# Time-strided row tiles of x, and the first input unit's products taken tile by tile as the tiles are turned

## The edit

Row tile t now holds rows t, t+4, t+8, ..., so its 128 columns are exactly row group t of the u units; the evictions write them to the columns `t:512:4` of `xt_hi` and `xt_lo`, which therefore hold the same values in the same places as before. TensorE turns tiles 0 and 1, then runs row group t of unit 0 as soon as tile t is turned and evicted, turning tile t+2 behind it (for t = 2 that is the stream tile); the stream's product follows. The loads are issued in the order x0, x1, unit 0, x2, x3, stream tile, units 1 and 2. ScalarE and VectorE get new orders: both halves of tiles 0 and 1, then unit 0, then the squares and evictions of tile 2, tile 3 and the stream tile in turn, and unit 1 last. The transposes get other PSUM banks, with waits to match.

```diff
--- before.py
+++ after.py
@@ -117,6 +117,16 @@
 OUT_ORDER = [2, 3, 0, 1]
 V_BANK = [0, 2, 3, 4, 5]
+TURN_BANK = [[4, 5, 6, 7], [1, 2, 3, 4], [5, 6, 7, 3], [1, 4, 5, 6]]
+STREAM_TURN = 7
+TURN_AFTER = []
+for _t in range(PT):
+    for _q in range(4):
+        _old = [4 * a + b for a in range(_t) for b in range(4) if TURN_BANK[a][b] == TURN_BANK[_t][_q]]
+        TURN_AFTER.append(_old[-1] + 1 if _old else 0)
+STREAM_AFTER = max(4 * _t + _q + 1 for _t in range(PT) for _q in range(4) if TURN_BANK[_t][_q] == STREAM_TURN)
@@ -543,12 +553,13 @@
             eng.tensor_tensor(now[:, 0], now[:, 0], tmp[:, 0], ALU.subtract)
             return eng.tensor_tensor(now[:, 1], now[:, 1], tmp[:, 1], ALU.add)
-        ACT_PIPE = [("sums", 0), ("root", 0), ("split", 0, 0), ("root", 1), ("split", 0, 1), ("sums", 2), ("root", 2),
-                    ("split", 1, 0), ("sums", 3), ("root", 3), ("split", 1, 1), ("split", 2, 0), ("split", 2, 1),
-                    ("split", 3, 0), ("split", 3, 1), ("unit", 0), ("sums", 4), ("root", 4), ("unit", 1), ("split", 4, 0)]
-        DVE_PIPE = [("root", 0), ("sums", 1), ("root", 1), ("split", 0, 0), ("split", 0, 1), ("root", 2), ("split", 1, 0),
-                    ("root", 3), ("split", 1, 1), ("split", 2, 0), ("split", 2, 1), ("split", 3, 0), ("split", 3, 1),
-                    ("unit", 0), ("root", 4), ("unit", 1), ("split", 4, 0)]
+        ACT_PIPE = [("sums", 0), ("root", 0), ("split", 0, 0), ("root", 1), ("split", 0, 1), ("split", 1, 0),
+                    ("split", 1, 1), ("unit", 0), ("sums", 2), ("root", 2), ("split", 2, 0), ("split", 2, 1),
+                    ("sums", 3), ("root", 3), ("split", 3, 0), ("split", 3, 1), ("sums", 4), ("root", 4),
+                    ("split", 4, 0), ("unit", 1)]
+        DVE_PIPE = [("root", 0), ("sums", 1), ("root", 1), ("split", 0, 0), ("split", 0, 1), ("split", 1, 0),
+                    ("split", 1, 1), ("unit", 0), ("root", 2), ("split", 2, 0), ("split", 2, 1),
+                    ("root", 3), ("split", 3, 0), ("split", 3, 1), ("root", 4), ("split", 4, 0), ("unit", 1)]
         DVE_SQUARES = [1]
         s5_c = {0: a["s5_c_re"], 1: a["s5_c_im"]}
         s5_b = {0: a["s5_b_re"], 1: a["s5_b_im"]}
@@ -591,9 +602,16 @@
             def small(dst, src):
                 sp.dma_start(dst, src).then_inc(small_loaded, 16)
-            for t in range(TT):
-                sp.dma_start(xrow[t][0:ROWS[t], :], x_rows[P * t:P * t + ROWS[t], :]).then_inc(rows_loaded[t], 16)
-            for n in range(RAW1):
+            def row_tile_load(t):
+                rows = x_rows[t:SEQ:PT, :] if t < PT else x_rows[SEQ:T, :]
+                sp.dma_start(xrow[t][0:ROWS[t], :], rows).then_inc(rows_loaded[t], 16)
+            row_tile_load(0)
+            row_tile_load(1)
+            load(0)
+            for t in range(2, TT):
+                row_tile_load(t)
+            for n in range(1, RAW1):
                 load(n)
             small(rows_in[R_CONV:R_CONV + CONV, :], a["w_conv"][0])
             for r, name in ((R_BCONV, "b_conv"), (R_BGLU, "b_glu"), (R_GMH, "g_mh"), (R_S5D, "s5_d")):
@@ -656,16 +674,17 @@
                 pe.wait_ge(diag_ready, t + 1)
                 n = ROWS[t]
                 for q in range(4):
-                    if t >= 2:
-                        pe.wait_ge(tr_lo, 4 * (t - 2) + q + 1)
+                    before = TURN_AFTER[4 * t + q] if t < PT else STREAM_AFTER
+                    if before:
+                        pe.wait_ge(tr_lo, before)
                     for k in range(4):
                         c = 4 * q + k
                         if t < PT:
-                            m = pe.matmul(psum[:, 4 * (t % 2) + q, P * k:P * k + n], xrow[t][:, P * c:P * (c + 1)],
+                            m = pe.matmul(psum[:, TURN_BANK[t][q], P * k:P * k + n], xrow[t][:, P * c:P * (c + 1)],
                                           diag[:, t, :], start=True, stop=True)
                         else:
                             for b in range(2):
-                                m = pe.matmul(psum[64 * b:64 * b + 64, 6, n * c:n * (c + 1)],
+                                m = pe.matmul(psum[64 * b:64 * b + 64, STREAM_TURN, n * c:n * (c + 1)],
                                               xrow[t][0:n, P * c + 64 * b:P * c + 64 * b + 64], diag[0:n, t, 0:n],
                                               start=True, stop=True)
                     if t < PT or q == 3:
@@ -687,8 +706,6 @@
             pe.wait_ge(g_loaded, 16)
             pe.transpose(psum[:, 7, 0:KT], g_rows[:], ident[0:KT, 0:KT]).then_inc(rows_turned, 1)
             pe.wait_ge(chan_ready, 1)
-            for t in range(PT):
-                transpose_rows(t)
             def time_rows(rp, k, t):
@@ -864,8 +881,18 @@
-            pe.wait_ge(tr_lo, 4 * PT)
-            for n in range(U_S5, U_V):
+            transpose_rows(0)
+            transpose_rows(1)
+            for t in range(PT):
+                pe.wait_ge(tr_lo, 4 * (t + 1))
+                for i in range(2):
+                    tile_part(0, i, t, 0, step_rows)
+                if t + 2 < TT:
+                    transpose_rows(t + 2)
+            pe.wait_ge(xs_ready, 2)
+            for i in range(2):
+                part_ends(stream_part(0, i, 0), i)
+            for n in range(U_S5 + 1, U_V):
                 group = min(n // 4, 2)
                 rows, block = (step_rows, 0) if n < U_KQ else (time_rows, 1)
                 for i in range(2):
@@ -877,20 +904,12 @@
                             m.then_inc(row_tile, 1)
                         if t % 2:
                             side_task(n, 2 * i + t // 2)
-                        if (n, i, t) == (0, 0, 1):
-                            transpose_rows(PT)
-                    if n == 0:
-                        continue
                     if n in (4, U_KQ) and i == 0:
                         pe.wait_ge(srow_ready, group)
                     m = stream_part(n, i, block)
                     if n >= U_KQ:
                         m = some_rows(n, i, 0, psum[0:RQ, 7, :], slice(TQ, T))
                     part_ends(m, i)
-                if n == 0:
-                    pe.wait_ge(xs_ready, 2)
-                    for i in range(2):
-                        part_ends(stream_part(n, i, block), i)
                 if n == 1:
                     turn_rows()
                 elif n == 2:
@@ -1256,20 +1275,20 @@
                 if stage == "sums":
                     if t not in DVE_SQUARES:
                         act.wait_ge(rows_loaded[t], 16)
-                        act.activation(junk[t == PT][0:n, :], xrow[t][0:n, :], ACT.Square,
+                        act.activation(junk[t >= 2][0:n, :], xrow[t][0:n, :], ACT.Square,
                                        accum_out=stat[0:n, 0, t:t + 1]).then_inc(ssq_ready, 1)
                 elif stage == "root":
                     act.wait_ge(mean_ready, t + 1)
                     act.activation(stat[0:n, 2, t:t + 1], stat[0:n, 1, t:t + 1], ACT.Sqrt).then_inc(root_ready, 1)
                 elif t == PT:
                     act.wait_ge(tr_done, 4 * PT + 1)
-                    act.activation(xt_hi[:, :, SEQ:], psum[:, 6, 0:KT * DSEQ].rearrange("p (k n) -> p k n", k=KT),
+                    act.activation(xt_hi[:, :, SEQ:], psum[:, STREAM_TURN, 0:KT * DSEQ].rearrange("p (k n) -> p k n", k=KT),
                                    ACT.Copy).then_inc(tr_hi, 1)
                 else:
                     for q in range(2 * part[0], 2 * part[0] + 2):
                         act.wait_ge(tr_done, 4 * t + q + 1)
-                        act.activation(xt_hi[:, 4 * q:4 * q + 4, P * t:P * t + n],
-                                       psum[:, (4 * t + q) % 8, :].rearrange("p (k n) -> p k n", k=4)[:, :, 0:n],
+                        act.activation(xt_hi[:, 4 * q:4 * q + 4, t:SEQ:PT],
+                                       psum[:, TURN_BANK[t][q], :].rearrange("p (k n) -> p k n", k=4),
                                        ACT.Copy).then_inc(tr_hi, 1)
             hi(2)
             act.wait_ge(gate_w_ready, 1)
@@ -1698,7 +1717,7 @@
                                       ALU.mult).then_inc(diag_ready, 1)
                 elif t == PT:
                     dve.wait_ge(tr_hi, 4 * PT + 1)
-                    dve.tensor_tensor(xt_lo[:, :, SEQ:], psum[:, 6, 0:KT * DSEQ].rearrange("p (k n) -> p k n", k=KT),
+                    dve.tensor_tensor(xt_lo[:, :, SEQ:], psum[:, STREAM_TURN, 0:KT * DSEQ].rearrange("p (k n) -> p k n", k=KT),
                                       xt_hi[:, :, SEQ:].bitcast(F32), ALU.subtract).then_inc(tr_lo, 1)
                     dve.wait_ge(tr_lo, 4 * PT + 1)
                     for part, src in enumerate((xt_hi, xt_lo)):
@@ -1707,8 +1726,8 @@
                 else:
                     for q in range(2 * part[0], 2 * part[0] + 2):
                         dve.wait_ge(tr_hi, 4 * t + q + 1)
-                        cols = (slice(None), slice(4 * q, 4 * q + 4), slice(P * t, P * t + n))
```

(3 more changed lines are left out.)

## The program it belongs to

```python
def rmsnorm(x, g):
    xf = x.astype(jnp.float32)
    y = xf * lax.rsqrt(jnp.mean(xf * xf, axis=-1, keepdims=True) + EPS)
    return (y * g.astype(jnp.float32)).astype(x.dtype)

...
    hm = rmsnorm(x, p['g_pre_mix'])
    proj = h @ p['w_in']      # split into q/k, v, output gate, two head gates, and u
...
    mix = jnp.concatenate([out_a, out_b], axis=-1).astype(h.dtype) @ p['w_out']
    x = x + rmsnorm(mix, p['g_post_mix'])
    hf = rmsnorm(x, p['g_pre_ffn'])
    ff = (jax.nn.silu(hf @ p['w_gate']) * (hf @ p['w_up'])) @ p['w_down']
```

## Baseline

| | before |
|---|---|
| median of 3 runs | 955.7 us (954.45 to 956.52) |
| the profiled execution | 959.61 us, span 957.8 us on the slowest core (all: 942.6 to 957.8) |
| TensorE matmul busy | 876.5 us, 92% of the span |
| VectorE busy | 613.8 us, 64% |
| ScalarE busy | 514.4 us, 54% |
| DMA | 204.85 MB, mean 214 GB/s |
| chain that ended last, by engine | PE 50%, DMA 28%, DVE 11%, ACT 5%, issue 4% |

### Its profile

The page is one execution under the profiler, slowest core; times in us unless marked ns, Lnnn a source line. Parts: engine busy times, 40 slices in busy tenths (PEclk is TensorE's granted clock), DMA queues, the critical chain, the costliest instruction groups (busy, mean ns, idle before and its releaser), DMA issues.

```text
span 957.8 us, 12370 instructions; the slowest of 8 cores (942.6 to 957.8 us)
## 1 busy us (share of the span) xinstructions
PE 876.5 (92%) x4954; PEld 611.5 (64%) x4954; DVE 613.8 (64%) x738; ACT 514.4 (54%) x689; POOL 247.8 (26%) x340
## 2 busy tenths in 40 slices
PE   5899999999999899989999999898988988989885
PEld 5799989777777666665567655555555554545553
DVE  3552225343384996708888877777777767777775
ACT  5442413443543424339685766666665656656564
POOL 0005803855497999910100000000000000000001
PEclk9899999999999999999999999999999999999998
DMA  9763431325522777489899999999999999999992
GB/s 235 127 92 46 68 66 51 102 69 111 107 63 54 119 140 139 111 272 298 220 327 313 302 312 319 311 315 318 316 317 312 317 310 308 313 310 312 308 326 100
DMA packets 110907, 204.85 MB, mean 214 GB/s; under 512 B 17021, under 2 KB 19281, under 8 KB 110002
## 3 DMA queue, kind: packets, MB, share of 16 engines
q1 hardware_dynamic: 107878, 199.86, 74.3%
q0 software_dynamic: 800, 3.09, 1.2%
q10 hardware_dynamic: 2172, 1.12, 0.5%
HBM read 202.21 MB, written 1.83 MB: 213 GB/s over the span
## 4 chain that ended last, share of the span: by engine, by line
PE 50%; DMA 28%; DVE 11%; ACT 5%; issue 4%; POOL 0%; POOLq 0%; SPq 0%; ACTq 0%; DVEq 0%
PE psum L709 22%; PE psum L681 12%; DMA raw<-in_w_up 9%; DMA raw<-in_w_gate 8%; DMA raw<-in_w_down 7%; DVE lo L1673 4%; PE psum L720 4%; ACT hi L1241 3%; PE psum L1185 3%; DVE lo L1660 3%; DMA c_old<-in_state_mlstm_c 2%; PE psum L733 2%; PE psum L803 1%; PE psum L792 1%; PE psum L815 1%
## 5 line engine op out<-in xcount | busy, mean ns | idle before, releaser
L1673 DVE TENSOR_TENSOR lo<-raw,hi 128x1024 fp32r<-128x1024 f32 x304 | 357.8, 1221 | 115.0 <-ACT hi L1241 114.8
L1241 ACT ACTIVATE hi<-raw 128x1024 fp32r<-128x1024 f32 x304 | 304.5, 1051 | 164.4 <-issue 107.3
L1660 DVE SCALAR_TENSOR_TENSOR lo<-raw,g_col,hi 128x512 fp32r<-128x512 f32 (+1 forms) x96 | 107.7, 1163 | 104.6 <-ACT hi L1225 59.1
L681 PE MATMUL psum<-hi,ht_hi 128*80 128x512 f32 x352 | 142.5, 405 | 26.8 <-DVE lo L1673 25.8
L709 PE MATMUL psum<-hi,xt_hi 128*128 128x512 f32 x320 | 134.1, 419 | 8.1 <-DVE lo L1660 8.1
L681 PE MATMUL psum<-lo,ht_hi 128*80 128x512 f32 x352 | 138.7, 394 | 0.0
L681 PE MATMUL psum<-hi,ht_lo 128*80 128x512 f32 x352 | 138.6, 394 | 0.0
L709 PE MATMUL psum<-lo,xt_hi 128*128 128x512 f32 x320 | 129.4, 404 | 0.0
L709 PE MATMUL psum<-hi,xt_lo 128*128 128x512 f32 x320 | 129.3, 404 | 0.0
L2280 POOL TENSOR_TENSOR xres<-xres,mix 80x512 f32<-80x512 f32 x3 | 4.2, 1404 | 428.5 <-DVE mix L2092 428.5
L681 PEld LDWEIGHTS psum<-hi,ht_hi 128*80 128x80 f32 x352 | 52.2, 148 | 77.6 <-DVE lo L1673 42.4
(11 more groups left out here) (392 smaller groups left out, 1142.7 us busy)
## 6 DMA issues: line engine op xcount, KB each, us to landing
raw<-in_w_gate SPq DMA_DIRECT2D x44, 1024.0 KB, 17.8
raw<-in_w_up SPq DMA_DIRECT2D x44, 1024.0 KB, 17.9
raw<-in_w_down SPq DMA_DIRECT2D x44, 1024.0 KB, 17.3
raw<-in_w_in SPq DMA_DIRECT2D x64, 512.0 KB, 5.9
raw<-in_w_out SPq DMA_DIRECT2D x16, 1024.0 KB, 19.6
xrow<-in_x_rows SPq DMA_DIRECT2D x4, 1024.0 KB, 12.1
raw<-in_w_glu SPq DMA_DIRECT2D x4, 1024.0 KB, 9.9
xres<-in_x_rows POOLq DMA_DIRECT2D x1, 640.0 KB, 10.7
```

The source lines that it names most:

```text
L681: m = pe.matmul(out, rows[rp][:, k0 + k, cols], w[wp][:, 512 * k:512 * (k + 1)], start=(first and k == 0 and wp == 0 and rp == 0), stop=(l ...
L1241: act.activation(hi_of(n)[:, half], raw_of(n)[:, half], ACT.Copy).then_inc(hi_ready, 1)
L1660: m = dve.scalar_tensor_tensor(out=lo_of(n)[:, cols], in0=raw_of(n)[:, cols], scalar=g_col[:, k:k + 1], in1=hi_of(n)[:, cols].bitcast(F32) ...
L1673: dve.tensor_tensor(lo_of(n)[:, half], raw_of(n)[:, half], hi_of(n)[:, half].bitcast(F32), ALU.subtract).then_inc(lo_ready, 1)
```

## Expected

The prediction took unit 0's end on TensorE as the bound: the 3.4 us wait returns as waits for diagonals, and low clock moves that end from 49.66 to near 50.4 us, 0.7 later. Predicted 956.4 us, range 951.5 to 960.5.

## Measured

The kernel needs nearly the same time, 0.47% more.

| | before | changed |
|---|---|---|
| median of 8 runs | 955.45 us | 959.5 us |
| ratio, 95% interval | | 1.0047 (1.0033 to 1.0061), about 4.5 us |
| the profiled execution | 959.61 us | 959.29 us |
| TensorE matmul busy | 876.5 us | 878.4 us |
| VectorE busy | 613.8 us | 619.1 us |

What follows compares the result with a forecast made beforehand.

Steps and rivals of the forecast that it cites:

- the end of unit 0 is what moves the end of the kernel: First 50 us: TensorE ends unit 0 at 49.66 us before, then runs without a gap, so that instant moves the end.
- the wait ahead of unit 0: TensorE, before unit 0's first product: the 3.4 us wait for hi and lo parts goes, given back as waits for diagonals.
- each tile's cycle: Opening stage, chain through ScalarE: transposes (4.05 us), last eviction, squares and diagonal, some 7.5 us.
- tile 3's diagonal is ready at 33.6 us: Opening stage: one cycle of some 7.5 us after tile 2's diagonal at about 26 us puts it at 33.6 us.
- tile 2's diagonal: Opening stage: ready at about 26 us, after hi of unit 0 to 23 us and squares of tile 2 to 25 us.
- the evictions of tiles 0 and 1: Opening stage: tiles 0 and 1 turned and evicted at about 20.5 us.
- the delay from tile 0's products at the low clock: Unit 0 on TensorE: tile 0's products at 4.73 us would push the chain by about 1.5 us.
- more short gaps mean more low clock: Opening stage, TensorE: low clock slows tile 0's products, pushing the chain by about 1.5 us, later ones perhaps more.
- about 0.7 us slower: Whole kernel: unit 0 ends near 50.4 us, 0.7 later than before, and the rest shifts alike; slower had chance 0.34.
- a time within 0.2% of before: Whole kernel: time within 0.2% of the kernel before, chance 0.38, against faster 0.28 and slower 0.34.
- the case of a low clock through most of the stage: Opening stage: the clock stays low for most of it, each cycle costs 2 us more, giving about 960 us.

## Afterwards

### Why the prediction had the side right and the size wrong

The 4.5 us have one main cause in two parts: costly evictions, and an order that puts them on the path. The evictions of the turned x write one fp32 value in every 16 bytes, which takes ScalarE 1143 ns instead of 597 and VectorE 1090 ns instead of 679 for the same 128x512 block. The new order puts these evictions, followed by the squares of the next tile, on the path of each tile. Each part costs time alone. Strided row tiles and strided writes in the old order made the kernel slower by a factor of 1.0069 (1.0054 to 1.0084). The new order (of loads, transposes and engine work) with writes to adjacent columns, whose later units read their time steps in a permuted order, took 1.0034 of before (1.0021 to 1.0047). With adjacent writes and the squares of the next tile moved ahead of the evictions, the time came to 0.9989 of before (0.9976 to 1.0001), against 1.0051 (1.0031 to 1.0070) for the changed kernel in the same rounds. Which part is the larger is not shown: moving the squares alone, with strided writes, gave 1.0025 (1.0013 to 1.0038), and its interval overlaps that of adjacent writes alone.

Step by step, the times being those of the changed kernel's slowest core:

- That the end of unit 0 is what moves the end of the kernel: right. TensorE idled 9.1 us before and 9.9 us after in the 402 us between unit 0 and the output projection. Unit 1 began 5.1 us later (53.9 against 48.8 us, means of the eight cores), the output projection 5.8 us later, and the time rose by 4.5 us.
- That the wait ahead of unit 0 is removed and given back as TensorE's waits for the diagonal matrices, without which a tile can't be turned: half right. Waits for diagonals came (1.1 and 1.0 us). The wait for unit 0's parts, 3.4 us before, was not removed but became 5.5 us: VectorE makes the low parts of unit 0 only behind the eight remainders of tiles 0 and 1, which now take it 1.0 us each.
- That each tile's cycle (transposes, last eviction, squares of the next tile, its diagonal) is a chain through ScalarE, some 7.5 us long: right in kind and close in size. The diagonals of tile 3 and of the stream tile came 7.8 us apart (39.03 and 46.83 us). In it, 3.9 us are four evictions back to back; the prediction had TensorE's transposes there (4.05 us) and one eviction of ordinary length.
- That tile 3's diagonal is ready at 33.6 us: missed by 5.4 us (39.03 us), and this is the step that failed. Its 5.4 us are 1.6 from tile 2's diagonal, which came at 27.62 us and not at about 26; 3.3 from tile 2's transposes, which waited behind tile 0's products until 30.89 us; and 0.5 or so from the cycle. Two terms were mis-sized. The first is the evictions of tiles 0 and 1, which were to be done at about 20.5 us, priced as evictions to adjacent columns. The strided ones took VectorE 7.89 us for eight in a row, to 24.15 us, so the first product began at 25.62 us; with adjacent evictions it began 1.7 us earlier (23.3 against 25.0 us, means of the eight cores). The second is the delay from tile 0's products at the low clock, given 1.5 us; they ran from 25.62 to 30.89 us, and tile 2's transposes began 3.3 us after their diagonal.
- That more short gaps mean more low clock: half right. After TensorE had idled 5.5 us, the mean granted clock from 25 to 34 us was 0.63, between its two levels of 1.2 and 2.4 GHz, and 12 products took 5.48 us, where later ones took 2.8. With TensorE kept busy through that gap by transposes that nobody reads, they took 3.19 us. The Trainium skill, "TensorE: Matmul & The Clock Gate", section "HAM oscillation — how this bites in real kernels", says that waits between short bursts of matmuls send the clock back to half rate; by that rule the trace agrees, 0.63 in the burst behind the wait. But the new 1.1 us wait for tile 3's diagonal brought no low clock: it was 1.00 from 34 to 48 us. Up to unit 1 the half clock cost 4.0 us (means of the eight cores), where it had cost 2.6 before, so it can stand for some 1.4 of the 5.1 us that the stage lost. How much of the measured time it is stays open: with the gap filled the stage ended 2.5 us earlier, but the time was 1.0045 of before (1.0028 to 1.0063), no different from the changed kernel's.
- That the result would be about 0.7 us slower: the side was right and the size was not, 4.5 us instead of 0.7; the largest chance (0.38) had gone to a time within 0.2% of before. The prediction took an eviction for an eviction, although the diff changes its destination from 128 adjacent columns to every fourth. That the measured 959.5 us still lies in the range, whose upper end was 960.5, and close to the 960 us given for the case of a low clock through most of the stage, is luck: that case didn't come, and strided evictions were in no case of the prediction.

There was a warning to be had beforehand. The Trainium skill, "SBUF — State Buffer", section "Door 1: The DMA port swizzle (why `[64,N]` ≈ `[32,N]`)", in its note on the SBUF's 16-byte lines, says that each access that goes to a new line pays a penalty. Here every written element lies 16 bytes from the last, and the traces agree: 1143 against 597 ns on ScalarE. The same passage counts a stride of four fp32 values as free; here exactly that stride cost 1.9 times, and the measurement decides. No run has another stride, so that the lines are the reason is not shown.

What is left unexplained is small. With adjacent evictions and the new order, unit 1 began 1.8 us late and the output projection 3.4 us late (453.9 against 450.5 us); with the squares ahead as well, unit 1 began 1.3 us early and the output projection 0.3 us late. On the way, TensorE idled 1.0 us more than before in both kernels (10.2 and 10.1 us against 9.1), and lost 0.6 and 1.1 us more to the half clock. That is about what each lost on the way (1.6 us); why it is so, no run isolates, and each figure is from one execution.

### What to carry to other kernels

When a change alters the access pattern of an instruction, price the instruction anew, even if shape, type and count stay: an eviction that writes every fourth fp32 took 1.9 times as long on ScalarE and 1.6 times on VectorE. If the engine had been hidden behind another at 0.9 us a block, it no longer is. And when work is cut into tiles that pass from engine to engine, compute the next tile's scale factor ahead of the present tile's evictions: with this change of order alone the kernel stood at 1.0025 of before (1.0013 to 1.0038), where the changed kernel stood at 1.0047 and 1.0051 in its own two comparisons. With evictions to adjacent columns the same change took the ratio from 1.0034 (1.0021 to 1.0047) to 0.9989 (0.9976 to 1.0001).

### What was not expected of the hardware

A 128x512 fp32 block evicted from PSUM takes ScalarE 597 ns to adjacent columns and 1125 to 1153 ns to columns 16 bytes apart (medians of each kernel's slowest core, in all kernels measured); VectorE's subtraction, which also reads one operand at that stride, goes from 679 to 1090 ns.
